# A macaron trunk with a pool, convolution and gated linear attention mixer: the mixer laid out anew, and the kernel's opening cut in halves

## The diff under test

The gate's 16 columns leave the projections: their weights stay in SBUF, scaled by the norm's gain, and are multiplied with `h` in the opening, in four column groups of TensorE; the second gate product follows inside the opening. Masked scores are formed head by head in blocks of 32x32, 64 deep, without the zeros that kept two heads of a tile apart; one level more (blocks of 32) is taken by mask, into a small tile. Each projection is cut in halves of its depth and a job stands between two halves. The values' products have the tokens along the free axis, so their output is channel-major; the head norm's sums are formed by TensorE across partitions, and the root is spread by TensorE. The output projection takes its first four depth tiles from buffers of their own, pool and convolution first. In the kernel's opening the input is loaded in two halves of its columns, the first between parts of the first unit, and the first unit is rounded and multiplied in halves; six warming products stand where there were eleven.

```diff
-WARM_START, WARM_BOUNDARY = 11, 3
+MIX_UNITS = 14
+TAU = 16.0
+WARM_START, WARM_BOUNDARY = 6, 3
...
 C_QK = 1024
-PROJ = (("glow", 2048, 128), ("v0", 1536, 256), ("pool", 0, 256), ("v1", 1792, 256), ("cb", 256, 256),
-        ("cc", 512, 256), ("cu", 768, 256), ("g0", 2064, 256), ("g1", 2320, 256))
-
-OUT = {name: n + 1 for n, name in enumerate(("glow", "qk", "v0", "pool", "v1", "cb", "cc", "cu", "g0", "g1"))}
+C_GLOW = 2048
+PROJ = (("v0", 1536), ("v1", 1792), ("pool", 0), ("cb", 256), ("cc", 512), ("cu", 768), ("g0", 2064), ("g1", 2320))
...
 BASE = 4
-LEVELS = (8, 16)
+LEVELS = (8, 16, 32)
 MASKED = 1 + len(LEVELS)
-JOBS = MASKED + 5
+TAILED = 3
+JOBS = MASKED + 4
...
+                for half in range(2):
+                    cols, ks = slice(half * 512, half * 512 + 512), slice(2 * half, 2 * half + 2)
+                    for tt in range(2):
+                        sp.dma_start(x_tok[:, tt, cols], x[0, tt * P:(tt + 1) * P, cols]).then_inc(x_in[half], 16)
+                    if half:
+                        sp.dma_start(dst[:, 0, ks], wg[:, ks, 0:256]).then_inc(raw_in[0], 16)
+                    sp.dma_start(dst[:, 1, ks], wu[:, ks, 0:256]).then_inc(raw_in[0] if half else first_in, 16)
...
+                for l in range(DEPTH):
+                    sp.dma_start(w_glow[:, l * KT:(l + 1) * KT, :],
+                                 w_in[l].rearrange("(k p) n -> p k n", p=P)[:, :, C_GLOW:C_GLOW + NMETA])\
+                      .then_inc(glow_in, 16)
...
                 if not final:
                     for kk in range(KT):
                         low_x(kk)
-                        if kk == 3:
-                            invert(pre_root, bnd + 1, pre_inv, phases[bnd]["t_in"])
+                    invert(pre_root, bnd + 1, pre_inv, phases[bnd]["t_in"])
+                    if phases[bnd]["kind"] == "mix":
+                        v_.wait_ge(pre_inv, bnd + 1)
+                        v_.wait_ge(glow_mm, phases[bnd]["m"] + 1)
+                        w4 = T // 4
+                        for j in range(4):
+                            rows_ = slice(32 * j, 32 * j + NMETA)
+                            last = v_.tensor_tensor(glow[:, j * w4:(j + 1) * w4], ps[rows_, 5, 0:w4], root4[rows_, 0:w4],
+                                                    ALU.mult)
+                        last.then_inc(glow_out, 1)
...
+                    ahead(4)
+                    v_.wait_ge(m_cleared, m + 1)
                     k_decay(0)
-                    ahead(4)
                     k_decay(1)
                     ahead(5)
                     exponents(2)
-                    out_of_psum("cb", c_b[:, :, :], 0, used=6)
                     exponents(3)
+                    ahead(6)
                     v_.wait_ge(masks_in, 16)
...
+                    ahead(8)
                     k_decay(6)
                     exponents(7)
+                    v_.wait_ge(r2_out, m + 1)
+                    out_of_psum("cc", c_cu[:, :, :], 2, 6, by=la[:, 1, :])
                     k_decay(7)
-                    ahead(8)
-
...
+                    out_of_psum("g0", g_out[:, 0:2, :], 2, 8)
+                    ahead(11)
+                    v_.wait_ge(o_root, m + 1)
+                    v_.reciprocal(la[:, 1, :], la[:, 0, :]).then_inc(o_inv, 1)
+
+                    def gated(a):
+                        v_.wait_ge(g_silu, 2 * m + a // 2 + 1)
+                        return v_.scalar_tensor_tensor(y_head[:, a, :], ps[:, 4 + a, 0:T], col("gla_norm", layer, a),
+                                                       g_out[:, a, :], ALU.mult, ALU.mult)
+                    gated(0)
+                    gated(1)
+                    out_of_psum("g1", g_out[:, 2:4, :], 0, 9)
+                    gated(2)
+                    gated(3).then_inc(og_done, 1)
+                    v_.wait_ge(og_done, m + 1)
+                    v_.wait_ge(o_bc, m + 1)
                     for a in range(4):
...
+
+                def decay_gate():
+                    pe.wait_ge(r_pre_out, bnd + 1)
+                    pe.wait_ge(mix_in, 48)
+                    for a in range(2):
+                        last = pe.matmul(ps[:, 4 + a, 0:T], w2[:, ph["layer"], a * P:(a + 1) * P], glow, start=True,
+                                         stop=True)
+                    last.then_inc(z_mm, 1)
...
+                            spread_pre()
+                        if ph["kind"] == "mix" and kg == 5:
+                            decay_gate()
...
-                    if j == 0:
-                        pe.wait_ge(pre_inv, bnd + 1)
-                        spread_roots(t0, pre_bc)
+                if ph["kind"] == "mix":
+                    pe.wait_ge(glow_ready, 1)
+                    w4 = T // 4
+                    for kk in range(KT):
+                        for j in range(4):
+                            last = pe.matmul(ps[32 * j:32 * j + NMETA, 5, 0:w4], w_glow[:, ph["layer"] * KT + kk, :],
...
+                    names = [n_ for n_, _ in PROJ]
+
+                    def part(name, bank, k0, k1):
...
+                        if k0 == 0:
+                            pe.wait_ge(unit_lo, u + 1 + RING)
+                        for kk in range(k0, k1):
+                            for mm in range(2):
+                                last = mm3(ps[:, bank + mm, 0:T], view(w_hi, kk, mm), view(w_lo, kk, mm), x_hi[:, kk, :],
+                                           x_lo[:, kk, :], kk == 0, kk == KT - 1)
+                        if k1 == KT:
+                            last.then_inc(unit_used, 1)
...
-                        def score(out_, a, s, t):
-                            return pe.matmul(out_, kd[:, j % 2, a, s], qd[:, j % 2, a, :, t], start=True, stop=True)
+                        def score(s0, rows, r, at, a, s, t):
+                            h_ = slice(64 * r, 64 * r + 64)
+                            n = t.stop - t.start
+                            return pe.matmul(ps[s0:s0 + rows, bank + r, at:at + n], kd[h_, j % 2, a, s], qd[h_, j % 2, a, t],
+                                             start=True, stop=True)
                         for a in range(2):
                             for ch in range(2):
-                                o, at = ch * P, bank + 2 * ch + a
...
-                                    for s0 in range(0, P, bs):
-                                        mid_ = o + s0 + hf
-                                        last = score(ps[s0:s0 + hf, at, 0:bs], a, slice(mid_ - hf, mid_),
-                                                     slice(mid_, mid_ + hf))
...
+                                        for s0 in range(0, P, 32):
+                                            sl = slice(o + s0, o + s0 + 32)
+                                            last = score(s0, 32, r, 32 * g, a, sl, sl)
+                                    elif j < JOBS - 2:
...
+                    opening(ph, lambda slot: k_view(slot, 4, 512), 0)
+                    part("v0", 6, 0, KT)
+                    wait_out("q")
+                    part("v1", 0, 0, KT)
+                    wait_out("k")
+                    part("pool", 2, 0, 4)
+                    job(0)
+                    pe.wait_ge(v_out, 2 * m + 2)
+                    for hh in range(HEADS):
...
+                    part("pool", 2, 4, KT)
+                    pe.wait_ge(vt_out, m + 1)
+                    job(1)
+                    part("cb", 0, 0, 4)
+                    taken(1)
+                    job(2)
+                    part("cb", 0, 4, KT)
+                    taken(2)
+                    job(3)
+                    wait_out("pool")
+                    part("cc", 2, 0, 4)
+                    taken(3)
+                    job(4)
+                    part("cc", 2, 4, KT)
+                    taken(4)
+                    job(5)
+                    wait_out("cb")
+                    part("cu", 0, 0, 4)
                     act_has(1)
-                    job(0)
-                    wait_out("pool")
-                    proj("cc", 2)
-                    taken(1)
-                    job(1)
+                    job(6)
                     wait_out("cc")
-                    job(2)
-                    taken(2)
-                    proj("cu", 4)
-                    taken(3)
-                    job(3)
                     pe.wait_ge(pool_win, m + 1)
                     for a in range(2):
-                        last = pe.matmul(ps[:, 6 + a, 0:T], wp[:, layer, a, :], y_tmp[:, a, :], start=True, stop=True)
+                        last = pe.matmul(ps[:, 2 + a, 0:T], wp[:, layer, a, :], y_tmp[:, a, :], start=True, stop=True)
                     last.then_inc(pool_mm, 1)
-                    act_has(2)
-                    job(4)
+                    part("cu", 0, 4, KT)
+                    act_has(3)
+                    job(7)
+                    pe.wait_ge(y_lo, 8 * m + 2)
+                    part("g0", 2, 0, KT)
+                    act_has(5)
```

(229 more changed lines are left out.)

380 lines of the change are left out of this document (169 added, 211 removed).

## The program it belongs to

```python
proj = rms_norm(h, mix_pre[l]) @ w_in[l]               # 1024 -> 2576 columns
p_pool, c_b, c_c, c_u, g_q, g_k, g_v, g_low, g_out = jnp.split(proj, split_idx, axis=-1)
y_pool = pool_mixer(p_pool, ...)                        # windows of 2, 4, 8, 16 tokens, then 64x64 products
y_conv = c_b * causal_conv3(c_c * c_u)
log_a = jax.nn.log_sigmoid(g_low @ w_g2 + b_g2) / 16    # the gate: rank 16 -> 256
# 4 heads, 64 keys and 128 values wide; b = cumulative sum of log_a
scores[t, s] = sum_d q[t, d] * k[s, d] * exp(b[t, d] - b[s, d])   for s <= t
o = scores @ v
o = o * lax.rsqrt(jnp.mean(o * o, axis=-1, keepdims=True) + EPS) * norm_g
y_gla = o * jax.nn.silu(out_gate)
mix = jnp.concatenate([y_pool, y_conv, y_gla], axis=-1) @ w_out[l]
h = h + rms_norm(mix, mix_post[l])
```

## The kernel as it stood

| what | before |
|---|---|
| time, median of 3 runs | 1091.48 us (1091.18 to 1094.08) |
| the profiled execution: its own time, its span | 1092.63 us, 1090.6 us |
| TensorE matmuls busy | 1066.9 us, 98%, 9080 instructions |
| VectorE / ScalarE / GpSimd busy | 619.5 (57%) / 501.9 (46%) / 244.7 us (22%) |
| chain that ended last, by engine | TensorE 93%, VectorE 4%, ScalarE 2%, issue 1%, DMA 1% |
| granted TensorE clock, mean | 0.99 |
| HBM traffic | 170.70 MB read, 157 GB/s over the span |

### Profiler output for the unedited kernel

The page is one execution under the profiler, slowest core; times in us unless marked ns, Lnnn a source line. Parts: engine busy times, 40 slices in busy tenths (PEclk is TensorE's granted clock), DMA queues, the critical chain, the costliest instruction groups (busy, mean ns, idle before and its releaser), DMA issues.

```text
span 1090.6 us, 21611 instructions
## 1 busy us (share of the span) xinstructions
PE 1066.9 (98%) x9080; PEld 1029.0 (94%) x9080; DVE 619.5 (57%) x603; ACT 501.9 (46%) x543; POOL 244.7 (22%) x162
## 2 busy tenths in 40 slices
PE   8999999999899999999999999999998999999997
PEld 7999999988798999999989999999987989999996
DVE  4745453488775644454375444535796756555443
ACT  5544444455445543443454434435553565434441
POOL 0333330016300233330004333200172003324100
PEclk8999999999999999999999999999989999999999
DMA  9765445644324455435636553456532337563531
GB/s 299 233 185 161 140 138 184 203 139 139 121 78 155 156 174 175 156 106 191 211 121 218 177 176 129 157 173 212 160 111 82 118 111 230 160 200 122 184 108 39
DMA packets 167651, 172.64 MB, mean 158 GB/s; under 512 B 6652, under 2 KB 160536, under 8 KB 167592
## 3 DMA queue, kind: packets, MB, share of 16 engines
q1 hardware_dynamic: 167416, 171.70, 49.4%
q10 hardware_dynamic: 176, 0.07, 0.0%
HBM read 170.70 MB, written 1.05 MB: 157 GB/s over the span
## 4 chain that ended last, share of the span: by engine, by line
PE 93%; DVE 4%; ACT 2%; issue 1%; DMA 1%; SPq 0%; DVEq 0%; ACTq 0%
PE ps L1079 24%; PE ps L1080 24%; PE ps L1081 23%; PE ps L1111 3%; PE ps L1096 3%; PE ps L1112 3%; PE ps L1194 2%; PE ps L1177 2%; PE ps L1178 2%; PE ps L1319 2%; PE ps L1138 1%; PE ps L1386 1%; DMA x_tok<-in_x 1%; PE ps L1205 1%; DVE h L690 1%
## 5 line engine op out<-in xcount | busy, mean ns | idle before, releaser
L650 DVE TENSOR_TENSOR w_lo<-raw,w_hi 128x2048 fp32r<-128x2048 f32 (+2 forms) x182 | 394.6, 2170 | 331.0 <-ACT w_hi L434 330.0
L1080 PE MATMUL ps<-x_lo,w_hi 128*128 128x272 f32 (+1 forms) x1616 | 464.5, 287 | 0.0
L1081 PE MATMUL ps<-x_hi,w_lo 128*128 128x272 f32 (+1 forms) x1616 | 463.6, 287 | 0.0
L1079 PE MATMUL ps<-x_hi,w_hi 128*128 128x272 f32 (+1 forms) x1616 | 463.4, 287 | 0.0
L434 ACT ACTIVATE w_hi<-raw 128x2048 fp32r<-128x2048 f32 (+2 forms) x182 | 322.2, 1770 | 235.0 <-PE ps L1081 189.2
L1079 PEld LDWEIGHTS ps<-x_hi,w_hi 128*128 128x128 f32 x1616 | 305.3, 189 | 2.3 <-issue 1.8
L1080 PEld LDWEIGHTS ps<-x_lo,w_hi 128*128 128x128 f32 x1616 | 304.8, 189 | 0.0
L1081 PEld LDWEIGHTS ps<-x_hi,w_lo 128*128 128x128 f32 x1616 | 304.5, 188 | 0.0
L1003 POOL TENSOR_TENSOR up<-gate,up 128x544 f32<-128x544 f32 (+1 forms) x44 | 59.3, 1349 | 513.2 <-ACT gate L503 513.2
L1079 PE MATMUL ps<-hid_hi,w_hi 128*128 128x272 f32 (+1 forms) x528 | 151.5, 287 | 0.0
L1081 PE MATMUL ps<-hid_hi,w_lo 128*128 128x272 f32 (+1 forms) x528 | 151.2, 286 | 0.0
(11 more groups left out here) (171 smaller groups left out, 956.9 us busy)
## 6 DMA issues: line engine op xcount, KB each, us to landing
raw<-in_ffn_wg SPq DMA_DIRECT2D x88, 512.0 KB, 4.0
raw<-in_ffn_wu SPq DMA_DIRECT2D x88, 512.0 KB, 4.9
raw<-in_ffn_wd SPq DMA_DIRECT2D x96, 384.0 KB, 3.2
raw<-in_w_in SPq DMA_DIRECT2D x40, 512.0 KB, 4.7
raw<-in_ffn_wd SPq DMA_DIRECT2D x32, 256.0 KB, 3.3
raw<-in_w_out SPq DMA_DIRECT2D x16, 512.0 KB, 4.6
x_tok<-in_x SPq DMA_DIRECT2D x2, 512.0 KB, 6.4
raw<-in_w_in SPq DMA_DIRECT2D x4, 256.0 KB, 3.1
```

The costliest lines, as they stand in the source:

```text
L650: v_.tensor_tensor(w_lo[:, slot, 0:n], raw[:, slot, 0:n], f32(w_hi[:, slot, 0:n]), ALU.subtract)\
L1079: pe.matmul(out_, wh, xh, start=first, stop=False)
L1080: pe.matmul(out_, wh, xl, start=False, stop=False)
L1081: return pe.matmul(out_, wl, xh, start=False, stop=last)
```

## Expected

TensorE, busy 98% of the span, was taken to bound the kernel. Savings of 14 to 15 us per mixer less new waits of 2 to 3, twice 12, gave 24, plus 1 for the opening: 1066 us, range 1054 to 1080.

## Measured

The edit saved 3.0% of the run time.

The changed kernel took 1060.52 us (median of 4 runs, 1058.49 to 1062.93), the kernel before 1092.25 us (median of 4, 1091.18 to 1094.08): a ratio of 0.9699, 95% interval 0.9673 to 0.9725, or 31.7 us less. The profiled execution's span went from 1090.6 to 1060.4 us. The page after: its heading, part 1 (busy us, share, instructions) and the head of part 4 (the chain).

A forecast was written before the change was run, and what follows sets the result against it.

The forecast's parts named there:

- some 19 us of work: Both mixers, TensorE: per mixer, gate 3.2 to about 1.1, first three jobs 6.9 to about 3, value products saving 3.7.
- 9 of waits: Both mixers: per mixer, waits of about 3 us for the last jobs and 1.7 for the last value tile go.
- the 24: Both mixers: 14 to 15 us saved in each, against new waits of 2 to 3; twice 12 gives 24.
- only TensorE's work and stalls count: Whole kernel: the change is worth the TensorE work and stalls removed from the two mixers, and little else.
- The masked jobs, 6.9 us to 3 with one more of them: Each mixer: first three jobs, 6.9 us, become small 32x32 products with one masked job more, about 3.
- The last jobs: Each mixer: TensorE's wait of about 3 us for the last jobs goes under half projections.
- The values' products, 8.0 us to 4.3: Each mixer: 12 value products instead of 24, in three sizes, take about 4.3 us, saving 3.7.
- The gate, 2.1 us per mixer: Each mixer: the gate's 24 products, 3.2 us, become about 1.1.
- The transposes against head sums, spreading and the root's transposes: Each mixer: twelve output transposes go, 2 us, but head sums, their spreading and the root's transposes cost as much.
- New waits of 2 to 3 us per mixer: Each mixer: VectorE's exponents, key decays and low parts must keep up with a job every 3.7 us, costing 2 to 3.
- The opening, 2 us gained at its start and half of it taken back: Kernel's opening: first projection product may start 2 us earlier, the gate's columns' loads can take that back; 1 us counted.

## Afterwards

### Why the prediction was right

The forecast was 1066 us, 1054 to 1080; the kernel took 1060.5. The main cause of the 31.7 us is the two mixers, where TensorE sets the pace almost without a break: from the first product of a mixer to the first of the next phase are 112.25 us where there were 126.85 in the first mixer, and 110.6 where there were 126.5 in the second, 30.4 together, and the profiled span fell by 30.2. By the rows of the two traces about 9 of the 30.4 us are waits (TensorE idle for 5.6 us in each mixer, now 1.1), about 4.5 are time that the kernel before lost to a low clock (1.6 and 2.9), and the rest, some 17, is less TensorE work.

For the two mixers the forecast had some 19 us of work and 9 of waits, set 5 of new waits against them, and had no term for the clock; that made 24. So what it named as the cause held, and the waits that go were sized well. The mixers gave 6.4 more than the 24 because the new waits did not come (5) and the clock gave 4.5, while the work shrank by some 2.4 less than forecast (estimates from the rows). That the total lies only 5.5 us off is in part luck, as these misses offset one another. Point by point:

- **That only TensorE's work and stalls count: right.** Forming the masked scores again as wide as before, with all other engines' work unchanged, added 5.54 us of TensorE work to each mixer, 11.1, and the time rose by 11.4 to 1071.9. The fourth masked job, which has no products for the tail of 16 tokens, takes 0.69 us as 32 products of 64x32x32 and 1.73 as four of 128x128x256, though both have 1024 columns in all. The Trainium skill, TensorEngine Tiling (Array Packing), Theoretical Speedup, gives up to 2 times for a dimension of at most 64 and up to 4 times for one of at most 32, by which 64x32 tiles would gain up to 8 times (an estimate); the trace agrees in kind, with 2.5 times.
- **The masked jobs, 6.9 us to 3 with one more of them: right.** They take 2.85, and the one more took 0.36 before, so they save 4.45 per mixer. The last jobs were forecast to lose about 3 us of waiting, and did: from 291.0 to 297.66 TensorE had been idle for 2.8 us, and now waits for none. That their products shrink too was not counted. All eight jobs with their gaps went from 13.98 us (2.25, 4.69, 0.36 and the 6.68 behind the pool's products) to 5.49 in each mixer; they are the largest part of the gain.
- **The values' products, 8.0 us to 4.3: too large a saving.** They take 4.68. The forecast put the whole of 3.7 us per mixer down to fewer products, from the 8.00 of the first mixer; but 1.6 of these were clock, granted at 0.79, and in the second mixer before the same products took 6.38 at full clock. The saving is 3.3 in the first mixer and 1.7 in the second, 5.0 for the 7.4 forecast. With the 24 token-major products put back into the changed kernel they took 6.69 us and the kernel 1064.3.
- **The gate, 2.1 us per mixer: right.** 24 products at 0.125 us became 0.95. The transposes against head sums, spreading and the root's transposes: 1.95 us went, 0.60 + 0.67 + 0.70 came, no difference.
- **New waits of 2 to 3 us per mixer, since VectorE must keep up with a job every 3.7 us: wrong.** No score product waits. VectorE was busy for 31.67 of the 38.50 us between the first job and the values' products, and its longest wait there, 4.9 us, is for TensorE. Its copies of masked scores became smaller with the layout, 0.44 us each where they were 1.32. Even with each projection run whole and two jobs behind it, the second job of three of the four pairs did not wait; that kernel took 1069.8 us, and its waits were for the copy of the token-major values (2.2 us in each mixer), for the pool's low part (0.5), a gap without a releaser (1.9), and a stretch at a clock of 0.57 behind the first of them.
- **The opening, 2 us gained at its start and half of it taken back: not settled, since the clock decides.** The first product starts at 10.90 us in place of 15.32, 4.4 earlier, but in the profiled execution the first mixer starts only 0.27 earlier (222.61 for 222.88): a wait of 2.3 us stands before the third unit's products, and then 24 of them run at 0.23 us in place of 0.125, 2.4 more. In another execution of the same opening, with only the values' products changed, the clock held and the first mixer started at 218.84, 4.0 earlier than before. With the constants loaded behind the first FFN's gate and up weights the wait was 0.8 us, the clock stayed at 1.00, the first mixer started at 218.13 and the kernel took 1058.7. The kernel before lost time there too, at a clock of 0.50 from 12.3 to 18.4 us.

Undone one at a time, the parts come to 11.4 (score blocks), 9.3 (halves, with the clock that their waits cost) and 3.8 (values), and the gate to 4.1 by the traces: 28.6 of 31.7 us. Parts that are undone alone needn't add up: the first is more than the change gained there (8.9), as it also widens the fourth masked job, which was narrow before. So the rest isn't assigned. Nor is about 1 us in each mixer, by which the gains told here exceed what the mixer gained.

### What to carry to other kernels

Where one engine is busy without a break, count every product between the large ones in full, and lay small ones out for its tiles before anything else: the score jobs, with their wide products and the gaps between the last of them, were the dearest part here. A gap in TensorE's work can cost twice, once as a wait and once more in the clock that it gets afterwards, so look at the granted clock of the stretch behind a gap before putting a slow product down to its shape. And an earlier start can be lost again at the next wait: see when a later point is reached, here the first mixer, and in more than one execution.

### What was not expected of the hardware

- The granted clock fell after short waits: to 0.50 for 5.6 us behind a wait of 2.3 us in the opening, to 0.57 over 6 us behind one of 2.2 us in the mixer, to 0.79 in the values' products of the kernel before, in its first mixer, and to 0.57 over 8 us behind one of 1.7 us in its second. It did not always: behind a wait of 1.6 us in the same opening it stayed at 1.00, as it did in the values' products of the second mixer before, behind the same idle 2.8 us as in the first. So such a wait cost its length alone, or about 1 to 3 us more in the clock; which of the two differed from execution to execution and from mixer to mixer, and what decides it is not shown. The changed kernel's four executions took 1058.49 and 1058.99 us at a mean clock of 0.998, 1062.05 at 0.994 and 1062.93 at 0.992. The Trainium skill, TensorE: Matmul & The Clock Gate, Part 1, gives the clock two levels, 1.2 and 2.4 GHz; the paces of 0.23 and 0.125 us for the same product, 1.84 to 1, nearly agree.
- Small fp32 products pack closely: 32 of them, each two instructions in the trace, in 0.69 us, 22 ns apiece.
